# Block-product MLP: sums of weights and hidden states by GpSimd, VectorE's additions ahead of its own sums, streamed halves asked for ahead of weights

## The edit

- VectorE's sums `up_sum`, `w_sum`, two of the four `h_sum` of a pass (s3 and the last A12), and the low halves of the streamed "S2" go to GpSimd.
- In `products`, VectorE empties the accumulators of k = 0 between its two remaining `h_sum`, which came first before; later, the first accumulator of each product is emptied ahead of the next weights' low half.
- In `up_products`, the sums into `hid` and the low halves are put in another order, with nothing between k = 5's low half and the first two sums of C22.
- ScalarE makes the high parts of B22u and B21 before the squares that preceded them, and (0, A11) of the first pass earlier, by `first_half_done`.
- The queue asks for "S3" half 1 ahead of B12, and "S4" half 1 goes into `s2_land`, so it no longer waits for half 0's low part.

The diff, cut to its core:

```diff
     def alongside(i, last):
+        sp.wait_ge(x_lo_done, x_no(i, "S3", 0))
+        load_x("S3", 1, x_land)
         sp.wait_ge(up_sum_done, 4 * i)
         load_dn(B12, i, 0, 1, b12_in)
-        sp.wait_ge(x_lo_done, x_no(i, "S3", 0))
-        load_x("S3", 1, x_land)
         sp.wait_ge(w_lo_done, w_up_no(i, 0))
         load_dn(B22, i, 1, 1, b22_in)
         sp.wait_ge(x_lo_done, x_no(i, "S3", 1))
         load_x("S4", 0, x_land)
+        sp.wait_ge(w_lo_done, w_up_no(i, 3))
+        load_x("S4", 1, s2_land)
         sp.wait_ge(w_lo_done, w_up_no(i, 4))
         load_dn(B21, i, 1, 0, b21_in)
-        sp.wait_ge(x_lo_done, x_no(i, "S4", 0))
-        load_x("S4", 1, x_land)
         sp.wait_ge(w_lo_done, w_up_no(i, 5))
         load_dn(B11, i, 0, 0, b11_in)
+        sp.wait_ge(x_lo_done, x_no(i, "S4", 1))
         if not last:
             load_x("S2", 0, s2_land)

...
             hidden(k % 2, H_OF[k])
             act.wait_ge(w_sum_done, 4 * i + min(k, 4))
             weights(ring_hi[k % 2], W_OF[k])
-            if k == 2:
+            if k == 3:
                 x_hi(i, "S2", 1, s2_land)
         act.wait_ge(dn_done, DU * i + done_by[6])
         act.wait_ge(up_sum_done, 4 * i + 2)
...
             act.activation(cols_of(C12, u), bank_a[u], ACT.Copy).then_inc(copied, 1)
+        x_hi(i, "S3", 0, x_land)
         act.wait_ge(b21u_in, 16 * i)
         weights(ring_hi[1], B21u)
-        x_hi(i, "S3", 0, x_land)
...
         act.wait_ge(up_done, units(i) + 16)
         weights(ring_hi[0], T1u)
         x_hi(i, "S4", 0, x_land)
-        for f in range(2):
-            finished(i, C21, f, 10 + 2 * f, 1 + f)
-        x_hi(i, "S4", 1, x_land)
+        x_hi(i, "S4", 1, s2_land)
         act.wait_ge(up_done, units(i) + 20)
         act.wait_ge(b22u_in, 16 * i)
         weights(ring_hi[1], B22u)
+        for f in range(2):
+            finished(i, C21, f, 10 + 2 * f, 1 + f)
         act.wait_ge(squared, squares(i) + 4)
         if not last:
             hidden(0, A11)
...
         else:
             act.wait_ge(b11_in, 16 * (i + 1))
             weights(ring_hi[0], B11)
+        if not last:
+            for f in range(2):
+                finished(i, C22, f, 14 + 2 * f, 3 + f)
             act.wait_ge(squared, squares(i) + 6)
             hidden(1, A12)
+            act.wait_ge(up_done, units(i) + 28)
+            act.wait_ge(b21_in, 16 * (i + 1))
+            weights(ring_hi[1], B21)
         for f in range(2):
             finished(i, C12, f, 18 + 2 * f, 5 + f)
-        act.wait_ge(up_done, units(i) + 28)
-        act.wait_ge(b22_in if last else b21_in, 16 * (i + 1))
-        weights(ring_hi[1], B22 if last else B21)
...
+    def up_sum(dst, x, z):
+        pool.tensor_tensor(dst, x, z, ALU.subtract).then_inc(up_sum_done, 1)
+
+    def w_sum(dst, x, z):
+        pool.tensor_tensor(dst, x, z, ALU.subtract).then_inc(w_sum_done, 1)
+
+    def h_sum(dst, x, z):
+        pool.tensor_tensor(dst, x, z, ALU.subtract).then_inc(s_done, 1)
+
+    def x_low(i, what, half, land):
+        pool.wait_ge(x_hi_done, x_no(i, what, half))
+        pool.tensor_tensor(x_to(1, half), x_half(land), x_to(0, half).bitcast(F32), ALU.subtract).then_inc(x_lo_done, 1)
+
+    def products(i):
+
+        pool.wait_ge(b22_in, 16 * i + 16)
+        pool.wait_ge(w_sum_done, 4 * i + 1)
+        pool.wait_ge(w_lo_done, w_dn_no(i, 0))
+        w_sum(B11, B22, T1)
+        w_sum(B12, B22, B12)
+        x_low(i, "S2", 0, s2_land)
+        pool.wait_ge(w_sum_done, 4 * i + 3)
+        pool.wait_ge(w_lo_done, w_dn_no(i, 1))
+        w_sum(B21, B21, B11)
+        pool.wait_ge(s_done, 4 * i + 3)
+        pool.wait_ge(h_lo_done, NP * i + 2)
+        h_sum(A12, A12, A11)
+        x_low(i, "S2", 1, s2_land)
+        pool.wait_ge(b11u_in, 16 * i + 16)
+        pool.wait_ge(b12u_in, 16 * i + 16)
+        pool.wait_ge(w_sum_done, 4 * i + 4)
+        pool.wait_ge(w_lo_done, w_dn_no(i, 3))
+        up_sum(T1u, B12u, B11u)
+        pool.wait_ge(b22u_in, 16 * i + 16)
+        pool.wait_ge(up_sum_done, 4 * i + 1)
+        up_sum(T2u, B22u, T1u)
+
+    def up_sums(i):
+        pool.wait_ge(up_sum_done, 4 * i - 2)
+        up_sum(B12u, B22u, B12u)
+        pool.wait_ge(b21u_in, 16 * i)
+        pool.wait_ge(w_lo_done, w_up_no(i, 2))
+        up_sum(B21u, B21u, T2u)
+
+    def first():
+        tail.pool_consts(pool)
+        for j in range(2):
+            low(1 + j, up_half(up_lo, j), up_half(up_raw, j), up_half(up_hi, j))
+        pool.wait_ge(b11_in, 16)
+        pool.wait_ge(b12_in, 16)
+        pool.wait_ge(squared, AFTER[1])
+        pool.wait_ge(x_step, X_RAW[-1])
+        pool.wait_ge(s1_lo_done, KH)
+        for r in range(3):
+            pool.wait_ge(x_stored[r], 16 * len(X_STORED[r::3]))
+        w_sum(T1, B12, B11)
+        h_sum(s3, A11, A21)
+        products(0)
+
+    def middle(i):
+        up_sums(i)
+        pool.wait_ge(b11_in, 16 * i + 16)
+        pool.wait_ge(b12_in, 16 * i + 16)
+        pool.wait_ge(x_lo_done, x_no(i, "S4", 0))
+        w_sum(T1, B12, B11)
+        pool.wait_ge(squared, squares(i) + 4)
+        pool.wait_ge(w_lo_done, w_up_no(i, 6))
+        h_sum(s3, A11, A21)
+        products(i)
+
+    passes(pool, first, middle, up_sums)
...
+                if u == UU - 1 and k == KH - 1:
+                    mm.then_inc(first_half_done, 1)
...
-    def adds(i, k, first):
+    def add_unit(i, k, t, first):
         n = DU * i + (done_by[k] + 1)
-        for t in range(TB):
+        if t == TB:
+            add(n + TB, cols(NT_P, (1, 0, 0, 0, 0, 0, 1)[k]), up_acc[:, k // 6, :])
+        else:
             dst = (U[:, t, :], cols(t, 0), U[:, t, :], cols(TB + t, 1), cols(TB + t, 0), cols(TB + t, 1), cols(t, 1))[k]
             add(n + t, dst, dn_acc[:, t, :], first and k == 0)
-        if k in (0, 1, 6):
-            add(n + TB, cols(NT_P, (1, 0, 0, 0, 0, 0, 1)[k]), up_acc[:, k // 6, :])
...
     def products(i, first=False):
-
-        adds(i, 0, first)
-        x_low(i, "S2", 0, s2_land)
         if first:
-            dve.wait_ge(b22_in, 16)
-            dve.wait_ge(w_sum_done, 1)
-            dve.wait_ge(w_lo_done, 1)
-            w_sum(B11, B22, T1)
-            w_sum(B12, B22, B12)
+            hidden_low(2, 1, A12)
+        else:
+            dn_low(i, 1)
+        add_unit(i, 0, 0, first)
+        add_unit(i, 0, 1, first)
+        dve.wait_ge(squared, squares(i) + 8)
+        dve.wait_ge(s_done, 4 * i + 1)
+        h_sum(A21, A21, A22, ALU.add)
+        add_unit(i, 0, 2, first)
+        dve.wait_ge(s_done, 4 * i + 2)
+        dve.wait_ge(h_lo_done, NP * i + 1)
+        h_sum(A11, A21, A11)
+        add_unit(i, 0, 3, first)
+        add_unit(i, 0, TB, first)
+        if not first:
+            sample_low(i, 2)
         sample_low(i, 3)
         for k in range(2, NP):
             hidden_low(NP * i + k + 1, k % 2, H_OF[k])
+            add_unit(i, k - 1, 0, first)
             dn_low(i, k)
-            adds(i, k - 1, first)
-            if k == 2:
-                dve.wait_ge(s_done, 4 * i + 3)
-                dve.wait_ge(h_lo_done, NP * i + 2)
-                h_sum(A12, A12, A11)
-                dve.wait_ge(w_sum_done, 4 * i + 3)
-                dve.wait_ge(w_lo_done, w_dn_no(i, 1))
-                w_sum(B21, B21, B11)
-                x_low(i, "S2", 1, s2_land)
-            if k == 5:
-                dve.wait_ge(b11u_in, 16 * i + 16)
-                dve.wait_ge(b12u_in, 16 * i + 16)
-                dve.wait_ge(w_sum_done, 4 * i + 4)
-                dve.wait_ge(w_lo_done, w_dn_no(i, 3))
-                up_sum(T1u, B12u, B11u)
-                dve.wait_ge(b22u_in, 16 * i + 16)
-                dve.wait_ge(up_sum_done, 4 * i + 1)
-                up_sum(T2u, B22u, T1u)
+            for t in range(1, ADDS[k - 1]):
+                add_unit(i, k - 1, t, first)
         up_low(i + 1, 0)
-        adds(i, NP - 1, first)
+        for t in range(ADDS[NP - 1]):
+            add_unit(i, NP - 1, t, first)
...
     def up_products(i, last):
         up_low(i, 1)
-        dve.wait_ge(up_sum_done, 4 * i - 2)
-        up_sum(B12u, B22u, B12u)
         if last:
             dve.wait_ge(added, S_END)
             u_into_h(0, 1)
+        x_low(i, "S3", 0, x_land)
         up_low(i, 2)
-        x_low(i, "S3", 0, x_land)
-        dve.wait_ge(w_lo_done, w_up_no(i, 2))
-        up_sum(B21u, B21u, T2u)
...
+        c22_first(i, 3)
         up_low(i, 5)
         x_low(i, "S4", 0, x_land)
+        c21_whole(i, 0)
+        c21_whole(i, 1)
+        x_low(i, "S4", 1, s2_land)
+        c21_whole(i, 2)
+        c21_whole(i, 3)
         if last:
             u_into_h(2, 3)
-        for u in range(4):
-            dve.wait_ge(up_done, units(i) + (17 + u))
-            dve.tensor_tensor(cols_of(C21, u), bank_a[u], cols_of(C12, u), ALU.add).then_inc(summed, 1)
-        x_low(i, "S4", 1, x_land)
         up_low(i, 6)
+        c22_whole(i, 0)
+        c22_whole(i, 1)
+        if last:
+            weight_low(w_dn_no(i, 0), L[0], B11, Q[0])
+        c22_whole(i, 2)
```

(156 more changed lines are left out.)

2 lines of the change are left out of this document (removed).

## What the kernel has to compute

```python
def rmsnorm(x, g):
    y = xf * lax.rsqrt(jnp.mean(xf * xf, axis=-1, keepdims=True) + EPS)
    return (y * g.astype(jnp.float32)).astype(x.dtype)

def sq_relu_mlp(x, w_up, w_down):          # x (tokens, 1024), w_up (1024, 4096), w_down (4096, 1024)
    return jnp.square(jax.nn.relu(x @ w_up)) @ w_down

# in reference(): layer 0 has a sparse attention as its mixer, layer 1 a gated linear attention
hp = hp + mp
hs = hs + ms
hp = hp + sq_relu_mlp(rmsnorm(hp, norm_ffn[i]), ffn_w_up[i], ffn_w_down[i])   # 1024 tokens
hs = hs + sq_relu_mlp(rmsnorm(hs, norm_ffn[i]), ffn_w_up[i], ffn_w_down[i])   # 8 x 16 tokens
```

## Where the time went without the edit

| | before |
|---|---|
| median of 3 runs | 3026.23 us (3023.44 to 3031.62) |
| the profiled execution: its own time | 3033.07 us |
| its span | 3031.3 us |
| PE busy (share of the span) | 2820.3 us (93%) |
| DVE busy | 2028.5 us (67%) |
| ACT busy | 1302.9 us (43%) |
| POOL busy | 407.4 us (13%) |
| mean granted TensorE clock | 0.973 |

### Its profile

How to read it: one execution, slowest core, us unless ns; L and a number is a source line. 1 busy time by engine, 2 the same in 40 slices (tenths; PEclk the granted TensorE clock), 3 DMA queues, 4 the chain that set the end, 5 groups by cost and what they waited for, 6 DMA issues and landing times. The chain is left out here.

```text
span 3031.3 us, 47631 instructions
## 1 busy us (share of the span) xinstructions
PE 2820.3 (93%) x17783; PEld 2541.4 (84%) x17783; DVE 2028.5 (67%) x3140; ACT 1302.9 (43%) x2177; POOL 407.4 (13%) x425
## 2 busy tenths in 40 slices
PE   8999999899999899899999999989999999998998
PEld 8889877679887788788879899978988788877887
DVE  4489799743878767876772356536287776777686
ACT  3377678752433443344341244433243344344433
POOL 2121201112100000000012244445210000000000
PEclk9999999999999999999999999999999999999999
DMA  4422612342221213131304333265222122212121
GB/s 144 109 70 74 170 28 43 63 156 68 97 95 52 96 65 100 45 102 59 100 16 147 105 97 110 83 244 203 70 97 92 55 94 67 89 56 94 67 90 74
DMA packets 220748, 279.29 MB, mean 92 GB/s; under 512 B 30433, under 2 KB 174753, under 8 KB 220594
## 3 DMA queue, kind: packets, MB, share of 16 engines
q1 hardware_dynamic: 220450, 276.68, 29.0%
q10 hardware_dynamic: 144, 0.52, 0.0%
HBM read 220.13 MB, written 57.03 MB: 91 GB/s over the span
## 5 line engine op out<-in xcount | busy, mean ns | idle before, releaser
L1341 DVE TENSOR_TENSOR h<-mlp_dn_acc,h 128x512 f32<-128x512 f32 x308 | 200.8, 683 | 47.1 <-PE mlp_dn_acc L1192 46.5
L1192 PE MATMUL mlp_dn_acc<-end_w_hi 128*128 128x512 f32 x392 | 162.3, 414 | 38.0 <-DVE mlp_both_u L1341 33.3
L464 PE MATMUL acc<-mid_w_hi,mid_xT_hi 128*128 128x256 f32 x648 | 190.6, 294 | 4.9 <-PEq L572 3.8
L464 PE MATMUL acc<-mid_w_hi,mid_xT_lo 128*128 128x256 f32 x648 | 185.3, 286 | 0.0
L464 PE MATMUL acc<-mid_w_lo,mid_xT_hi 128*128 128x256 f32 x648 | 185.2, 286 | 0.0
L1192 PE MATMUL mlp_dn_acc<-end_w_hi,early 128*128 128x512 f32 x400 | 163.4, 409 | 0.0
L1192 PE MATMUL mlp_dn_acc<-end_w_lo,end_w_hi 128*128 128x512 f32 x392 | 160.0, 408 | 0.0
L464 PEld LDWEIGHTS acc<-mid_w_hi,mid_xT_hi 128*128 128x128 f32 x648 | 126.2, 195 | 6.0 <-issue 4.5
L1192 PEld LDWEIGHTS mlp_dn_acc<-end_w_hi 128*128 128x128 f32 x392 | 77.3, 197 | 62.1 <-DVE mlp_both_u L1341 35.5
L464 PEld LDWEIGHTS acc<-mid_w_hi,mid_xT_lo 128*128 128x128 f32 x648 | 126.3, 195 | 0.0
L464 PEld LDWEIGHTS acc<-mid_w_lo,mid_xT_hi 128*128 128x128 f32 x648 | 126.2, 195 | 0.0
(11 more groups left out here) (574 smaller groups left out, 9707.1 us busy)
## 6 DMA issues: line engine op xcount, KB each, us to landing
mlp_pool_w<-x_sums SPq DMA_DIRECT2D x84, 576.0 KB, 3.7
mlp_pool_w<-in_ffn_w_up SPq DMA_DIRECT2D x42, 512.0 KB, 4.8
spare_w<-in_ffn_w_down SPq DMA_DIRECT2D x32, 512.0 KB, 4.7
proj_w_raw<-in_a_w_in SPq DMA_DIRECT2D x8, 1024.0 KB, 5.8
mid_w_raw<-in_ffn_w_down SPq DMA_DIRECT2D x16, 512.0 KB, 5.0
end_w_raw<-in_ffn_w_down SPq DMA_DIRECT2D x16, 512.0 KB, 5.0
x_sums<-mlp_pool_w SPq DMA_DIRECT2D x24, 288.0 KB, 2.1
spare_w<-in_b_w_in SPq DMA_DIRECT2D x6, 1024.0 KB, 5.6
```

What stands on the lines that cost most here:

```text
L464: mm = pe.matmul(self.acc[:, i % NA, 0:u["n"]], x[c][:, k, u["t"] * P:(u["t"] + 1) * P], w[a][:, s, k, 0:u["n"]], start=(n == 0), stop=(n ...
L1192: mm = pe.matmul(dst, lhs(c, f), rhs(a, f), start=(n == 0 and not onto), stop=(n == 2 * len(TERMS) - 1), skip_group_check=onto)
L1341: dve.tensor_tensor(dst, acc, dst, ALU.add).then_inc(added, 1)
```

## Measured

New time over old: 0.9836, so faster.

The changed kernel takes 2975.59 us (median of 4 runs, 2973.34 to 2983.34) where the kernel before takes 3025.78 us on the same chip (4 runs, 3023.44 to 3031.62): a ratio of 0.9836, 95% interval 0.9813 to 0.9859. The forecast was 2976 us.

A forecast was written before the change was run, and what follows sets the result against it. TensorE was taken to set the pace in the two MLPs' 12 looped passes, waiting 8.1 us a pass for VectorE. A little over 4 us a pass saved, 12 x 4.2 = 50 us, gave 2976 us, between 2905 and 3050 us.

The forecast's parts named there:

- GpSimd gives part of the gain back: In `products`, six to eight of twelve moved operations cost VectorE 1 to 2 us each, about 10 us a pass back.
- The waits behind C22 and the streamed halves go: In the MLP passes, TensorE's waits behind C22's sums and the streamed halves go, about 3 us a pass.
- The wait at the second block of the second multiplication: Second `products` block: accumulators not empty because two hidden sums came first; wait shrinks about 1 us net of new ones.
- The clock: Granted TensorE clock, low after the larger gaps, costs 3.5 us more a pass; a third of that loss goes.
- 3 + 1 + 1.2 us a pass: Per pass: C22 and streamed-half waits about 3 us, second-block wait about 1 us, a third of the 3.5 us clock loss.
- its ceiling: Over 12 passes, all TensorE waits for VectorE and the clock loss gone would give 12 x 11.6 = 139 us.

## Review

### Why the prediction was right in its time, and which of its terms were not

**The cause of the outcome.** Two large effects of opposite sign. The new order of VectorE's, ScalarE's and the queue's instructions alone, with all sums on VectorE, takes 2924 us: 105 us off. Putting the twelve sums and low halves of a pass on GpSimd, as whole instructions of 1024 columns, gives 51 us of that back, and 2976 us is left. On the old order the same move costs 79 us (3108 us against 3030 us).

**GpSimd gives part of the gain back: right in kind, too small in size.** The forecast read from two rows that a VectorE operation with both operands in SBUF does not proceed beside a GpSimd one, while one that reads an accumulator does. In the changed kernel the same hidden sum takes 1.21 us alone and 3.10 us beside GpSimd, and additions from PSUM keep 0.68 us. The Trainium skill says this in "SBUF — State Buffer", section "Who interferes with whom": a VectorE instruction with two SBUF inputs contends with a GpSimd instruction that reads SBUF; its section "SBUF: two separate sides" says that whichever starts first gets the shared ports for the whole instruction. By that rule, the trace agrees: 3.10 us against 1.21 us, and the two engines take turns by instruction.

The size: the forecast gave VectorE's standing 1 to 2 us for each of six to eight operations, about 10 us a pass, a little less than the 15 us taken off, so that VectorE would still be relieved. With GpSimd's instructions cut to 32 columns VectorE is busy 1850 us, and 2039 us with whole ones: 189 us of standing, 13.5 us for each of the 14 passes that have these sums (168 operations; the forecast reckoned with 12 passes). With all sums on VectorE it is busy 2027 us, so the move relieved it of nothing. In the kernel's time the standing is worth 119 us (2976 us against 2857 us), 9.9 us for each of 12 passes; that this is near the forecast's 10 us is luck, as those were VectorE's time and not TensorE's.

**What is held is one instruction, and the forecast reckoned with the work.** It set 34 us of GpSimd work against a pass of some 93 us, and a price on each operation that lands in the second multiplication. In quarters GpSimd does all of the work, is even longer busy (1080 us against 868 us in the whole kernel, its own standing and the fixed cost of more instructions included), and costs TensorE nothing that shows: VectorE's longest stand is about 0.6 us, and the kernel takes 2860 us against 2976 us, and against 2857 us with 32 columns. The price is the length of one instruction at a place where TensorE's next operand is in the queue behind it, 2.2 us of waiting and then 4 us at a granted clock of 0.57, and not the sum.

**The waits behind C22 and the streamed halves go, about 3 us a pass: right.** They were 7.4 + 4.7 us in four passes and no row of them is left. Before, VectorE had a low half and a hidden sum, 1.22 us each, ahead of C22's sums; in the new order the first two sums of C22 stand directly behind the low half of k = 6's weights (not of k = 5's).

**The wait at the second block of the second multiplication "because two hidden sums came first": the step that failed.** In the kernel before, VectorE came late to these sums. It had stood idle 2.98 us for the high half of a weight (B21), which ScalarE made only after the squares:

```profile
start us, us, engine line op out<-in xcount [idle before <-releaser]
...
2471.29 1.23 DVE L1314 TENSOR_TENSOR end_w_lo<-end_w_raw,end_w_hi 128x1024 fp32r<-128x1024 f32 x1 [2.98 <-ACT end_w_hi L980]
2472.44 2.48 DVE L1334 TENSOR_TENSOR mlp_hid<-mlp_hid 128x1024 f32<-128x1024 f32 x2
...
2475.77 0.79 PE L1192 MATMUL mlp_dn_acc<-end_w_hi 128*128 128x512 f32 x1 [2.68 <-DVE mlp_both_u L1341]
```

With the order of VectorE's additions and sums put back, and the rest of the new order kept, that wait is 0.45 us and the kernel takes 2932 us against 2924 us, ratios 0.9666 and 0.9652 with overlapping intervals. With ScalarE's squares put back ahead of the weights instead, the kernel takes 2963 us, 39 us of the 105; the wait at the second block is 0.23 us then, and 1.30 and 2.94 us follow at the third and the fourth. So the place of the sums decides little more than at which block the lateness shows, and part of the lateness is ScalarE's. Neither of the two alone brings the 2.7 to 4.2 us back to the second block; both together were not put back.

**The clock.** The forecast gave back a third of 3.5 us a pass, 14 us in 12 passes. The mean over the kernel went from 0.973 in the profiled execution of before to between 0.976 and 0.980 in the four of after, and that is 9 to 21 us of some 3000 us, an estimate: about right. It was 0.983 with the order alone and 0.990 with the quarters. From 2300 to 2870 us of the changed kernel each of the ten waits of over 2 us was followed by a granted clock of 0.57 to 0.63 over 4 us.

**The sum, and luck in it.** The forecast's terms, 3 + 1 + 1.2 us a pass, make 5.2 us, 62 us in 12 passes and 2964 us; it wrote 4.2 us and 50 us. The measured 50 us are near the slip and not the terms. In the two traces TensorE's waits in both MLPs fell from 127.0 to 85.5 us, 3.5 us for each of 12 passes where the forecast had 4: the waits behind C22 and the halves gave 40.7 us, 3.4 us a pass (forecast 3); the waits at the blocks of the second multiplication went from 74.6 to 72.4 us, 0.2 us a pass (forecast 1); the first passes' waits grew by 4.2 us in the two MLPs; the other 2.8 us were waits put down to no engine. That the blocks' term is small is the difference of two large ones, the gain of the order and the standing behind GpSimd, neither of which the forecast had in TensorE's time. Nor did its ceiling hold, 139 us were all of the loss to go: the quarters took 170 us off. The same 50 us seen another way: the matmuls of the first multiplication run from the second to the last pass of an MLP, in the second MLP for 639.8 us before and 619.3 us after, in the first for 650.3 and 626.7 us, 44 us less together.

**Open.** ScalarE's squares make 39 of the order's 105 us and VectorE's additions at most some 8, each put back alone. The rest, some 60 us, was not taken apart. The waits for C22 and for streamed halves were 26.4 and 14.3 us in both MLPs before and are gone in every kernel that keeps the order of the first multiplication and of the queue; with 1.7 us of clock behind each of the 14 waits for C22 (0.76 over 7 us before) that is about 65 us, an estimate, so they are the likely part; neither was undone alone. In the changed kernel the first pass of each MLP waits 6.3 and 6.8 us, where it waited 4.2 and 4.7 us: beside whole GpSimd instructions two low halves in a row take 6.67 us there, and with the quarters the waits are 3.0 and 3.5 us.

### What to carry to other kernels

An engine that is full sets the wait wherever the next accumulator happens to be due: look for where it last stood idle, and for whom, before its own order is changed. Work moved from VectorE to GpSimd as whole instructions was not taken off VectorE here, as both worked on SBUF (busy 2039 us with 168 operations fewer, 2027 us with all of them), so what was won must be read from the mean duration of VectorE's instructions and not from their number. Cut the moved work into short instructions: here that was worth 116 us against whole ones, more than twice the whole change, and 64 us against leaving the work on VectorE.

### What the runs showed of the hardware that was not expected

- VectorE gets in between two GpSimd instructions that follow each other at once. Two VectorE sums of 1.2 us took 7.02 us between whole GpSimd instructions of 2.4 us of work, and a 128-column subtraction of 0.28 us took up to 2.44 us; between quarters a 1024-column sum took 1.79 us.
- The other way round GpSimd stands as well: 2.40 us became 3.41 us beside VectorE, and four quarters of 1024 columns took 4.90 us. Cutting has a price of its own: a quarter takes 0.74 us undisturbed, four about 3.0 us against 2.40 us whole.
- One wait of 2.2 us of TensorE was followed by a granted clock of 0.57 in the 4 us behind it, that is mostly at the lower of its two levels, 1.2 GHz; with waits nearly gone, it stayed at 1.00 over 350 us. Not every wait has that price: one of 2.28 us in the changed kernel, one of 2.95 us with the order alone and one of 1.61 us in the kernel before were followed by 1.00 over 4 us.
